# The last gate tile stored in four quarters, the experts' buffers placed over them

## The edit

The last gate tile (T = 4) is stored in four DMAs of 32 blocks each, each with a semaphore of its own, in place of two halves. The experts' buffers over stage0 are placed anew: gelu, gates, dots and the first coef pair over quarter 0, the other coef pairs over quarter 1, the v pairs over quarters 2 and 3; each is waited for by its own quarter. The gate rows 0 and 1 are loaded from ScalarE's queue after the quarter 0 is stored, and no longer from SyncE's queue after the whole tile. PE waits for the parts of x2 one by one in the first products.

```diff
--- before.py
+++ after.py
@@ -1679,6 +1679,7 @@
 TC = 2
 CH = ND // TC
 OUTS_HELD = 4
+QUARTER = P // 4
 OUTS_ADDED = 2 * DT - OUTS_HELD
 Y_UNITS = 16
 BEFORE_ADDS = (2, 4, 4, 3, 3, 0)
@@ -1776,15 +1777,17 @@
             early("beside_neg_i2", [P, D - P - ND])
             apart = early("apart_squared", [P, 2, BY_ACT, P])
 
-        v = [[sb(f"v_{part}{j}", [P, D], F32R) for part in ("hi", "lo")] for j in range(BLK)]
-        coef = [[sb(f"coef_{part}{j}", [P, ND], F32R) for part in ("hi", "lo")] for j in range(BLK)]
         w = [sb(f"gelu{r}", [P, ND]) for r in range(2)]
         gates = [sb(f"gates{r}", [P, ND]) for r in range(2)]
         fold = sb("fold_sel", [P, NS])
         dots = sb("dots", [P, DOTS, GROUP])
         share = sb("share", [P, 2, GROUP])
         gate = sb("gate6", [P, ROWS])
-        sb("beside_stage0", [P, P * P - 2 * BLK * (D + ND) - 4 * ND - NS - DOTS * GROUP - 2 * GROUP - ROWS])
+        coef = [[sb(f"coef_{part}0", [P, ND], F32R) for part in ("hi", "lo")]]
+        sb("beside_quarter0", [P, QUARTER * P - 6 * ND - NS - DOTS * GROUP - 2 * GROUP - ROWS])
+        coef += [[sb(f"coef_{part}{j}", [P, ND], F32R) for part in ("hi", "lo")] for j in range(1, BLK)]
+        sb("beside_quarter1", [P, QUARTER * P - 2 * (BLK - 1) * ND])
+        v = [[sb(f"v_{part}{j}", [P, D], F32R) for part in ("hi", "lo")] for j in range(BLK)]
         y = sb("y_dense", [P, DT, D])
         x2 = [sb(f"x2_{part}", [P, KD, ND], F32R) for part in ("hi", "lo")]
         x_tok1 = sb("x_tok1", [P, D])
@@ -1803,6 +1806,7 @@
         rows_used = sems("rows_used")
         staged = sems("staged")
         stored = [sems(f"stage_stored{r}") for r in range(2)]
+        last_stored = [sems(f"last_stage_stored{p}") for p in range(4)]
         GROUPS = ND // E_GROUP
         PER_TILE = P // E_GROUP
 
@@ -1865,6 +1869,7 @@
 
             def load_gates(i):
                 table = io["gates"].rearrange("(b p t) a -> b p (t a)", p=P, t=ND)
+                sp.wait_ge(last_stored[i // QUARTER], 16)
                 sp.dma_start(gates[i % 2][:, :], table[i, :, :]).then_inc(g_loaded[i % 2], 16)
 
             def load_x2(part):
@@ -1881,15 +1886,17 @@
                         load_x2(part)
                     load_raw(1)
                     load_raw(2)
+                sp.wait_ge(staged, (T + 1) * PER_TILE)
+                if T == DT - 1:
+                    for p in range(4):
+                        b = slice(p * QUARTER, (p + 1) * QUARTER)
+                        sp.dma_start(spread[:, b, T * P:(T + 1) * P], stage[T % 2][:, b, :]).then_inc(last_stored[p], 16)
+                    continue
                 for half in range(2):
-                    sp.wait_ge(staged, (T + 1) * PER_TILE)
                     b = slice(half * HD, (half + 1) * HD)
                     sp.dma_start(spread[:, b, T * P:(T + 1) * P], stage[T % 2][:, b, :]).then_inc(stored[T % 2], 16)
             sp.wait_ge(act_gated, GROUPS)
             load_raw(3)
-            sp.wait_ge(stored[0], 32 * (DT - DT // 2))
-            load_gates(0)
-            load_gates(1)
             sp.wait_ge(u_lo, 1)
             load_raw(RAWS)
             sp.wait_ge(x2_lo, KD)
@@ -1974,6 +1981,8 @@
                 for c in range(TC):
                     since(pe, gelu_done, i * AN + (c - 1))
                     for k in range(KD):
+                        if isinstance(i, int) and i == 0 and c == 0:
+                            pe.wait_ge(x2_lo, k + 1)
                         for a, b in ((0, 0), (0, 1), (1, 0)):
                             ins = nc.tensor.matmul(bank[:, c, 0:CH], u[r][a][:, k * P:(k + 1) * P],
                                                    x2[b][:, k, c * CH:(c + 1) * CH], start=(k == 0 and a == b),
@@ -2010,7 +2019,6 @@
                                            row1[g % RING][:, j, :], row2[g % RING][:, j, :], start=True, stop=True)
                 ins.then_inc(rows_used, 1)
 
-            pe.wait_ge(x2_lo, KD)
             pe.wait_ge(staged, GROUPS)
             for i in range(2 * BLK + 1):
                 if i == BLK + 1:
@@ -2045,11 +2053,15 @@
             def split_v(i):
                 src = raw_is_loaded(("v", i))
                 since(act, y_in_psum, i // BLK * YN)
+                if i % 2 == 0 and i < BLK:
+                    act.wait_ge(last_stored[2 + i // 2], 16)
                 nc.scalar.copy(v[i % BLK][0][:, :], src).then_inc(v_hi, 1)
 
             def split_coef(i):
                 act.wait_ge(weighed, i + 1)
                 since(act, y_in_psum, i // BLK * YN)
+                if i == 1:
+                    act.wait_ge(last_stored[1], 16)
                 nc.scalar.copy(coef[i % BLK][0][:, :], w[i % 2][:, :]).then_inc(coef_hi, 1)
 
             def gelu_dots(slot):
@@ -2093,7 +2105,12 @@
                 act.wait_ge(x2_loaded[k // X2_PART], 16)
                 nc.scalar.copy(x2[0][:, k, :], x2_whole[:, k, :]).then_inc(x2_hi, 1)
             act.wait_ge(x2_lo, KD)
-            act.wait_ge(stored[0], 32 * (DT - DT // 2))
+            act.wait_ge(stored[0], 32 * (DT // 2))
+            act.wait_ge(stored[1], 32 * (DT // 2))
+            act.wait_ge(last_stored[0], 16)
+            table = io["gates"].rearrange("(b p t) a -> b p (t a)", p=P, t=ND)
+            for i in range(2):
+                act.dma_start(gates[i][:, :], table[i, :, :]).then_inc(g_loaded[i], 16)
             for slot in order:
                 kind, i = slot
                 if kind == "a":
@@ -2210,7 +2227,7 @@
             for k in range(KD):
                 dve.wait_ge(x2_hi, k + 1)
                 rest(x2[1][:, k, :], x2_whole[:, k, :], x2[0][:, k, :], x2_lo)
-            dve.wait_ge(stored[0], 32 * (DT - DT // 2))
+            dve.wait_ge(last_stored[0], 16)
             for slot in order:
                 kind, i = slot
                 if kind == "a":
```

## The program it belongs to

```python
        s = jnp.einsum('thcd,hcnd->thcn', q, sub_keys, preferred_element_type=jnp.float32)
        ...
        expert = jnp.take_along_axis(cid, sel, axis=-1)
        g = jax.nn.softmax(sc, axis=-1)
        a = jnp.einsum('td,thkd->thk', xb, u_tab[expert], preferred_element_type=jnp.float32)
        coef = (g * jax.nn.gelu(a, approximate=False)).astype(xb.dtype)
        return jnp.einsum('thk,thkd->td', coef, v_tab[expert])
```

## The kernel as it stood

| | us |
|---|---|
| time, median of 3 runs (lowest, highest) | 3515.42 (3513.04, 3516.43) |
| span of the profiled execution | 3511.3 |
| PE busy (share of the span) | 3161.5 (90%) |
| VectorE busy | 2633.4 (75%) |
| ScalarE busy | 1201.4 (34%) |
| GpSimd busy | 1268.9 (36%) |
| stores of gate tiles, 4096 KB each, median from issue to landing (10) | 30.2 |
| blocks v, 512 KB each, median from issue to landing (128) | 6.8 |
| gate rows, 320 KB each, median from issue to landing (128) | 6.2 |

### One profiled run, no edit

The page is one execution under the profiler, slowest core; times in us unless marked ns, Lnnn a source line. Parts: engine busy times, 40 slices in busy tenths (PEclk is TensorE's granted clock), DMA queues, the critical chain, the costliest instruction groups (busy, mean ns, idle before and its releaser), DMA issues. The chain is left out here.

```text
span 3511.3 us, 57168 instructions
## 1 busy us (share of the span) xinstructions
PE 3161.5 (90%) x20115; PEld 2654.5 (76%) x20115; DVE 2633.4 (75%) x6123; ACT 1201.4 (34%) x2252; POOL 1268.9 (36%) x1188
## 2 busy tenths in 40 slices
PE   6999588999759987677599999999999999999998
PEld 5778355566536666577589999898999989999897
DVE  6554355433119999699489898898989889898898
ACT  5444144444323332299313222231222322222131
POOL 0000113222200000000265665656656566665654
PEclk9999799999879998699799999999999999999999
DMA  4312678988578883357999999999999999999997
GB/s 151 123 64 75 223 260 299 327 275 274 182 298 288 315 292 120 130 165 215 360 350 348 338 352 344 351 352 353 349 338 349 355 347 354 335 353 343 350 349 268
DMA packets 393552, 992.98 MB, mean 283 GB/s; under 512 B 36914, under 2 KB 159667, under 8 KB 390003
## 3 DMA queue, kind: packets, MB, share of 16 engines
q0 software_dynamic: 147040, 595.54, 46.7%
q1 hardware_dynamic: 243938, 383.50, 31.8%
q10 hardware_dynamic: 2368, 11.54, 0.8%
HBM read 911.53 MB, written 146.41 MB: 301 GB/s over the span
## 5 line engine op out<-in xcount | busy, mean ns | idle before, releaser
L1978 PE MATMUL banks<-x_hi,u_hi 128*128 128x320 f32 x2048 | 634.6, 310 | 39.6 <-ACT gelu L2110 30.4
L1978 PE MATMUL banks<-x_lo,u_hi 128*128 128x320 f32 x2048 | 634.4, 310 | 0.0
L1978 PE MATMUL banks<-x_hi,u_lo 128*128 128x320 f32 x2048 | 634.4, 310 | 0.0
L1939 POOL DMA_INDIRECT uv_row<-in_v_rows,expert_tok x384 | 495.0, 1289 | 354.1 <-DVE y_tok_space L2170 244.7
L1939 POOL DMA_INDIRECT uv_row<-in_u_rows,expert_tok x384 | 500.4, 1303 | 317.8 <-DVE dots L2144 218.2
L2170 DVE SCALAR_TENSOR_TENSOR y_tok_space<-uv_row,share,y_tok_space 128x1024 f32<-128x1024 f32 x415 | 533.7, 1286 | 2.5 <-DVE share L2152 0.5
L2144 DVE CUSTOM_DVE_ANT_0 uv_row<-uv_row,x_tok 128x1024 f32<-128x1024 f32 x416 | 508.3, 1225 | 0.9 <-issue 0.9
L1995 PE MATMUL banks<-v_hi,coef_hi 128*128 128x512 f32 x1280 | 499.1, 390 | 5.1 <-issue 5.1
L1995 PE MATMUL banks<-v_lo,coef_hi 128*128 128x512 f32 x1280 | 499.0, 390 | 0.0
L1995 PE MATMUL banks<-v_hi,coef_lo 128*128 128x512 f32 x1280 | 498.6, 389 | 0.0
L1978 PEld LDWEIGHTS banks<-x_hi,u_hi 128*128 128x128 f32 x2048 | 386.0, 188 | 41.2 <-issue 30.6
(11 more groups left out here) (252 smaller groups left out, 5388.7 us busy)
## 6 DMA issues: line engine op xcount, KB each, us to landing
keys_ps<-in_cache_k SPq DMA_DIRECT2D x256, 256.0 KB, 4.8
values_ps<-in_cache_v POOLq DMA_DIRECT2D x256, 256.0 KB, 4.5
uv_raw<-in_u SPq DMA_DIRECT2D x128, 512.0 KB, 6.9
uv_raw<-in_v SPq DMA_DIRECT2D x128, 512.0 KB, 6.8
scratch_gates<-stage SPq DMA_DIRECT2D x10, 4096.0 KB, 30.2
gates<-scratch_gates SPq DMA_DIRECT2D x128, 320.0 KB, 6.2
out_win_k_out<-in_state_k POOLq DMA_DIRECT2D x8, 4088.0 KB, 14.4
out_win_v_out<-in_state_v POOLq DMA_DIRECT2D x8, 4088.0 KB, 26.8
```

The costliest lines, as they stand in the source:

```text
L1939: pool.indirect_dma_start(out=rows[n % ROWS][:, :], out_offset=None, in_=io["u_rows" if kind == "u" else "v_rows"], in_offset=bass.Indirec ...
L1978: ins = nc.tensor.matmul(bank[:, c, 0:CH], u[r][a][:, k * P:(k + 1) * P], x2[b][:, k, c * CH:(c + 1) * CH], start=(k == 0 and a == b), sto ...
```

## Timing with the edit

Change in run time: +0.22%.

The changed kernel took 3520.45 us (median of 15 runs, 3518.26 to 3526.88); the kernel before, timed beside it, took 3513.35 us (15 runs, 3511.2 to 3521.47). The ratio is 1.0022, 95% interval 1.0014 to 1.0029: slower by 7.1 us. Each ratio and its interval are estimated from the single runs and need not equal the quotient of the two medians.

The account below looks back on a forecast made before the run. PE was taken to bound the kernel after 1800 us, so handover gains last: tile 2 starts 8.1 us earlier, less 2.5 for a slower start leaves 5.6, and v 1 cuts it to 4.4; forecast 3511 us, range 3505 to 3516.

Parts of the forecast that it names:

- PE is busy all the time at a granted clock of 1.00, so what is won lasts to the end: Experts' loop after 1800 us: PE busy in all 1650 us, so time won at the handover should last.
- The forecast way to slower, late loads at the handover: Second-queue gate reads and earlier row fetches delay last stores, v 0 and v 1 over 15 us together: 3523 us; slower 0.05.
- The quarter lets PE run activation tile 1 early: Handover from gate tiles to experts: first quarter stored about 1691 us or some us later, then PE goes straight to tile 1.
- The load of v 0 behind the stores holds the next step: SyncE's queue: v 0 lands near 1727, so tile 2 starts near 1728.6, 8.1 us earlier than before.
- PE has idled again and pays its slower start a second time: PE at activation tile 2: a slower start after idling costs about 2.5 us, leaving 5.6 us won.
- v 1 then decides, and 4.4 us are left: Start of tile 3: v 1, perhaps 2 us earlier, lets it start near 1739 or 1740, not 1743.9; 4.4 us taken.
- the forecast of no change within 0.2%: Whole kernel: time within 0.2% of before, given a chance of 0.68, against 0.27 faster and 0.05 slower.

Follow-up runs that it names:

- The two kernels with the early handover and coef back in line: Changed kernel with coef pair 0 moved up by 480 bytes: 3509.81 us; changed kernel with the four coef pairs side by side, up against v: 3510.60 us.

## Afterwards

### Why the prediction was wrong

The main cause of the measured outcome is where the change put one pair of buffers. Coef pair 0 (the high and the low part of the first of every four experts' coefficients, which the output products read as their stationary operand) came to lie at byte 39360, 32 bytes further past a multiple of 512 bytes than v and the other coef pairs, and each of 30 repeats of the experts' loop (four experts) then took 0.353 us longer, in the output products alone: 10.6 us. Moving that pair by 480 bytes in the changed kernel brought the repeat from 55.74 back to 55.38 us and the time to 3509.8 us, 2.4 under before. Moving coef in the kernel before, pair 0 by 32 bytes and the others by 512, brought the repeat from 55.38 to 55.73 us and the time to 3523.7 us, 11.5 above before.

- **PE is busy all the time at a granted clock of 1.00, so what is won lasts to the end**: this step failed. A busy share of 100% says nothing of how long a product takes. PE was as busy after, at the same granted clock, and did 9235 products between 1800 and 3450 us and not 9285. The Trainium skill, Perfetto Trace Analysis, "Identifying the Most-Contended Engine", warns that the busy share of products is no good measure of how near TensorE is to its limit and points to that of the weight loads; the trace agrees, as the weight loads' busy time in this window fell from 1509.06 to 1500.77 us while that of the products stayed at 1650.00. The prediction took the new places in memory as free: the sum left them out without a reason, they cost 10.6 us, and the range of 3505 to 3516 had no room for that. The forecast way to slower, late loads at the handover, was not it either: with the old places and all the rest of the change, the waits apart that these places need, the kernel took 3512.8 us against 3513.3.
- **The quarter lets PE run activation tile 1 early**: right, but the first quarter was taken to be stored 11 us after its issue or some us later, and came at 24.8 us. GpSimd's fetches of expert rows were issued in the same stretch, with 394 GB/s moved in all between 1680 and 1700 us; that they delayed the quarter is argued, not shown. It cost nothing, since tile 1 was done before v 0 came.
- **The load of v 0 behind the stores holds the next step**: right. ScalarE waited 16.26 us for it, and PE 13.17 us. Tile 2 started 51.0 us after the stores' issue, and not 56.9: 5.9 us won where 8.1 were forecast, as v 0 came later than forecast: its split began 49.5 us after the stores' issue, where about 47 were taken.
- **PE has idled again and pays its slower start a second time**: right. Tile 2 took 9.4 us (1735.61 to 1744.98) behind the 13.17 us of idle time, where a tile in the running stream takes 7.04; the granted clock was 0.53 between 1726 and 1740 us.
- **v 1 then decides, and 4.4 us are left**: right in kind, a little large. ScalarE waited 1.80 us for v 1, and tile 3 started 3.3 us earlier than before. The two kernels with the early handover and coef back in line took 2.4 and 2.7 us less than before; only for the second does the interval (0.998 to 0.9999) keep clear of 1.

The account, from the issue of the last tile's stores on: by the issue of gate row 6, just ahead of the repeats, the changed kernel is 2.3 us ahead, over the next 30 repeats it loses 10.6, and from gate row 126 to the end it loses 1.0 more (64.2 us against 63.2; the same stretch took 62.9 to 64.2 us in the other runs, wherever pair 0 lay). That is 9.3 us, the difference of the two traces. The medians of all runs differ by 7.1 us. By medians pair 0's place costs 10.6 us (3520.45 against 3509.81) and the handover wins 2.4 to 2.7, which would make some 8; so the account closes to about 1 us. With pair 0 in line the forecast of no change within 0.2% would have held: the two such kernels took 3509.8 and 3510.6 us.

### What to carry to other kernels

A change that moves buffers changes more than their waits: the time of the products that read them can depend on their addresses, so a loop that didn't change is still to be timed, by the distance of two like marks in the trace before and after. Where PE is shown as busy all the time, count its products in a window, or take the distance from one product's start to the next; the busy share can't show this. When buffers are set apart by padding, keep the starts of those that are read together at the same rest over a larger power of two (512 bytes served here; of smaller ones only 64 was tried, and it was not enough), by putting the padding ahead of the buffer and not behind it. Freeing one thing early (the gelu buffers) wins only up to the next one in the same queue: the load of v 0 stood behind the very stores that were cut into quarters.

### What the runs showed of the hardware

- The time of a stream of fp32r products depends on where its operands start. With the stationary operand of one of four pairs set off by 32 or 64 bytes within 512, the 120 output products of a repeat took 0.31 to 0.35 us more, about 3 ns each on average, at an unchanged granted clock of 1.00. The same rest over 64 bytes is not enough (repeat 55.69 us against 55.38).
- The extra time is not spread evenly. In the kernel before, the median distance from one product's start to the next is 227 ns at each of the twelve places (three products for each of four pairs). With pair 0 at 448 bytes over a multiple of 512, in the changed kernel (v and the other pairs are at 416), it is 229 to 231 ns at pair 0, 229 to 235 at pair 1, 231 at the first product of pair 2, 234 at the last product of pair 3, and 226 or 227 elsewhere. With pair 0 at 480 bytes it is 231 to 236 at pair 0, 228 to 233 at pair 1, and 226 or 227 elsewhere. So products are slow too whose own buffers did not move within 512 bytes: the last of pair 3 is one behind which pair 0 comes next. The medians of the three kinds of product (389 to 394 ns) mix all four pairs and hide this.
- The Trainium skill, TensorE: Matmul & The Clock Gate, "Step-by-step: what each phase is for", states that TensorE has two independent SBUF read ports, and that loading the next weights doesn't take read bandwidth from the running product. By that alone one would expect the place of coef to cost nothing; here it cost 0.31 to 0.35 us a repeat, and the measurement decides. That these two reads are what meets is not shown.
- Open: whether it is coef pair 0's offset against v and the other pairs or the rest of 416 bytes over a multiple of 512 itself, whether 128 or 256 bytes would serve in place of 512, and which reads meet (PE's own two, or those of another engine). In every fast kernel here v and all coef pairs had the same rest, so the runs don't tell.
